# Unsplit float32 weights outside the first MLP, taps four a matmul from shifted copies, and a second layer in token rows

### What is the reference?

```python
h = rms_norm(x, norm_g)
u = h @ w_in + b_in;  a, gate = split(u);  u = a * sigmoid(gate)
u = depthwise_conv(u, dw, 31 taps, causal) + dw_b
u = silu(layer_norm(u, ln_g, ln_b))
x = x + u @ w_out + b_out
x = x + square(relu(rms_norm(x, mlp_norm_g[0]) @ w_up[0])) @ w_down[0]
q, k, v = split(rms_norm(x, attn_norm_g) @ w_qkv + b_qkv)   # 16 heads, 2 key/value heads
logits = rms_norm(q) . rms_norm(k) / 8 + rel_bias, window of 128, one sink a head
x = x + softmax(logits) v @ w_o + b_o
x = x + square(relu(rms_norm(x, mlp_norm_g[1]) @ w_up[1])) @ w_down[1]
```

### Which lines change?

It rewrites most of the kernel. Only the first MLP keeps split weights and operands. Everywhere else a matmul reads the raw chunk as float32, so there is one matmul a product, one result, and no copy of a right half. The six buffers of the halves hold raw chunks before and after the first MLP; together with two in the place of the residual there are 17 places. The last places of a chunk are freed when its matmuls are done.

All 31 taps (32 with one zero) go to TensorE. The channels of `w_in` are permuted inside a tile, so that four on-chip DMAs on ScalarE's queue make from `glu` a `stack`: 32 channels at four shifts in the 128 partitions, for each of four quarters of the tile. A matmul with a 128x32 stationary operand then does four taps of 32 channels, and 8 groups of taps times 4 quarters make 32 matmuls of 192 columns a tile, the quarters at column positions 0, 32, 64 and 96 of the array. POOL makes the stationary operands.

In the second layer the stationary operand is 128x64 (the tokens), and the two halves of 1024 output columns go to partitions 0 to 63 and 64 to 127 of one bank. Results stay in token rows; they are turned by transposes. The scores' bias, the key mask and a bias for queries are loaded on ScalarE's queue, and a matmul with the identity puts the bias into PSUM ahead of the scores.

```diff
+QUARTER = 32
+SHIFTS = 4
+GROUPS = 8
-WIDE = 512
+WIDE = 1024
...
-PE_TAPS = [8] * (KT - 2) + [13, 15]
-SIDE_TAPS = [3] + [4] * (KT - 3) + [3, 5]
-DVE_TAPS = [TAPS - n - side for n, side in zip(PE_TAPS, SIDE_TAPS)]
...
+            for q in range(2):
+                ks = slice(q * KT // 2, (q + 1) * KT // 2)
+                sp.dma_start(XIN[:, ks, :], x_t[:, ks, :]).then_inc(x_landed[q], 16)
+                sp.dma_start(raw(0)[:, q * half:(q + 1) * half],
+                             w_all[0][:, q * half:(q + 1) * half]).then_inc(first_landed[q], 16)
...
+                elif before is not None and C_UP0 <= before < C_KV and PLACE[c] < RAW_RING:
+                    sp.wait_ge(*split_of(before))
+                elif before is not None:
+                    sp.wait_ge(tile_mm, used(before))
...
+            def plain(bank, c, j, k, operand, width, start, stop):
+                return pe.matmul(bank[:, 0:width], raw_pair(c)[:, k, j * P:(j + 1) * P], operand, start=start,
+                                 stop=stop)
...
+            def rows_product(c, bank, k0, operand, last):
+
+                landed(pe, c)
+                wide = raw(c)[:].rearrange("p (k n) -> p k n", k=KW)
+                for kk in range(KW):
+                    k = k0 + kk
+                    for h in range(2):
+                        mm = pe.matmul(bank[h * OWN:(h + 1) * OWN, :], operand[:, k, :],
+                                       wide[:, kk, h * 512:(h + 1) * 512], start=k == 0, stop=k == last)
+                    mm.then_inc(tile_mm, 1)
...
             def conv_taps(m):
                 pe.wait_ge(diag_done, m + 1)
-                pe.wait_ge(u_done, m + 1)
+                pe.wait_ge(stack_landed[m % 2], 16 * SHIFTS * (m // 2 + 1))
...
+                for g in range(GROUPS):
+                    for q in range(SHIFTS):
+                        mm = pe.matmul(PS[4 + m % 2][q * QUARTER:(q + 1) * QUARTER, 0:W], DG[m % 2][:, g, q, :],
+                                       STACK[m % 2][:, q, SHIFTS * g:SHIFTS * g + W], start=g == 0,
+                                       stop=g == GROUPS - 1, tile_position=(0, q * QUARTER))
...
+            pe.wait_ge(bias_done, 1)
+            pe.wait_ge(kv_scaled, 2)
+            pe.wait_ge(r_done, 2)
+            pe.wait_ge(rc_done, 1)
+            for i in range(4):
+                pe.matmul(PS[i][:, 0:2 * (W + 1)], IDENT,
+                          BIAS[:, 2 * i:2 * i + 2, :].rearrange("p j k -> p (j k)"), start=True, stop=False)
...
+            def stack(m):
+
+                act.wait_ge(u_done, m + 1)
+                if m >= 2:
+                    act.wait_ge(pe_conv, m - 1)
+                for s in range(SHIFTS):
+                    act.dma_start(STACK[m % 2][s * QUARTER:(s + 1) * QUARTER],
+                                  U[m % U_RING][:, s:s + STK]).then_inc(stack_landed[m % 2], 16)
...
+            for e in range(2):
+                src = bass.AP(scratch.tensor, e * RV + P - 1 + WINDOW - (W - 1),
+                              [[1, OWN], [2 * RV, PAIRS], [1, W]])
+                act.dma_start(BIASR[e * OWN:(e + 1) * OWN], src).then_inc(bias_in, 16)
+            act.dma_start(KEY_MASK[:], key_mask).then_inc(bias_in, 16)
+            act.dma_start(BQ[:], b_q_rows).then_inc(bias_in, 16)
...
+            def diagonals(m):
+
+                if m >= 2:
+                    pool.wait_ge(pe_conv, m - 1)
+                pool.tensor_tensor(
+                    out=DG[m % 2][:].rearrange("p g q c -> p (g q) c"),
+                    in0=DW[:, m * GROUPS * SHIFTS:(m + 1) * GROUPS * SHIFTS].unsqueeze(2).broadcast_to(
+                        [P, GROUPS * SHIFTS, QUARTER]),
+                    in1=QUARTER_MASK.unsqueeze(1).broadcast_to([P, GROUPS * SHIFTS, QUARTER]),
+                    op=ALU.mult).then_inc(diag_done, 1)
```

More of the change, by code:

```diff
@@ L399, in product, with raw_pair @@
[L399 to L409 removed]
+            def raw_pair(c):
+                return raw(c)[:].rearrange("p (k n) -> p k n", k=KT)
@@ L538, in wide_products @@
-            def wide_products(c, bank, first, last, operand):
-                wh, wl = wide_chunk(c)
-                pe.wait_ge(*split_of(c))
-                for kk in range(KW):
-                    k = first + kk
-                    pe.matmul(bank[:], operand[:, k, :], wh[:, kk, :], start=k == 0, stop=False)
-                    mm = pe.matmul(bank[:], operand[:, k, :], wl[:, kk, :], start=False, stop=k == last)
-                    if kk % 2 == 1:
-                        mm.then_inc(tile_mm, 1)
@@ new lines, in _ @@
+            plain_by_k(C_KV, PS[0:2], A1, W, lambda k: pe.wait_ge(a1_done, k + 1))
+            stats = [(0, (sq_sum, 3)), (KT - 2, (sq_done, 3 * KT - 1)), (KT - 1, (sq_done, 3 * KT))]
+            for n, (k, wait) in enumerate(stats):
+                pe.wait_ge(*wait)
+                for h in range(2):
+                    mm = pe.matmul(PS[3][h * OWN:(h + 1) * OWN, 0:2], SQ[:, k, WINDOW:W], ONES[:, 0:2], start=n == 0,
+                                   stop=n == 2)
+            mm.then_inc(stat_mm, 1)
@@ new lines, in _ @@
+                    if kh == 0 and g == 0:
+                        pe.wait_ge(xr_squared, 1)
+                        pe.matmul(PS[1][:, 0:1], TOK_ONES, RC[:, 4:5], start=True, stop=True).then_inc(r2_mm, 1)
+                    if kh == 1 and g >= 1:
+                        turn_hidden(g - 1)
+            for kh in range(HT // KW):
+                if kh % 4 == 0:
+                    pe.wait_ge(h1_done, kh // 4 + 1)
+                rows_product(C_DOWN1 + kh, PS[0], kh * KW, H1, HT - 1)
+                if kh == 1:
+                    turn_hidden(FF // WIDE - 1)
@@ new lines, in _ @@
+            for m in range(KT):
+                gate(m)
+                stack(m)
+                if m == LN_FIRST + 1:
+                    hi_of_chunk(C_UP0)
+                    act.wait_ge(mean_mm, 1)
+                    act.activation(MU[:], PS[6][:, 0:W], ACT.Copy, scale=1.0 / (LN_FIRST * P)).then_inc(mean_done, 1)
+                if m == LN_FIRST + 2:
+                    hi_of_chunk(C_UP0 + 1)
+                    for e in range(4):
+                        deviation_square(e)
+            act.preload_act_table(ACT.Sqrt)
```

1353 lines of the change are left out of this document (554 added, 799 removed).

### What did one profiled run look like?

One profiled execution on the slowest core, in us unless ns is written; L12 is line 12 of the kernel. 1 busy time (PEld: TensorE's weight loads), 2 busy tenths in 40 slices (PEclk: granted clock), 3 DMA queues, 4 the chain that ended last, 5 costly groups with the idle time before them and its releaser, 6 DMA issues.

```text
span 494.2 us, 5969 instructions; the slowest of 8 cores (489.4 to 494.2 us)
## 1 busy us (share of the span) xinstructions
PE 386.1 (78%) x2144; PEld 348.9 (71%) x2144; DVE 405.1 (82%) x544; ACT 275.9 (56%) x428; POOL 254.6 (52%) x192
## 2 busy tenths in 40 slices
PE   0887477594739999999999999975578767975775
PEld 0786477593629899999999999964546656764544
DVE  1959999999985799889866666689766799999993
ACT  3687444477245656656655455462455856756660
POOL 1168555658583938444320000095165767657990
PEclk9999579887757999999999999998779999889997
DMA  8998222202202466766674856897348797886000
GB/s 226 335 346 319 85 87 85 85 3 85 85 0 86 171 202 227 255 219 212 251 255 171 266 212 205 275 271 290 110 149 263 284 303 251 277 281 212 0 5 17
DMA packets 14462, 92.14 MB, mean 186 GB/s; under 512 B 1584, under 2 KB 3168, under 8 KB 3552
## 3 DMA queue, kind: packets, MB, share of 16 engines
q1 hardware_dynamic: 14288, 91.58, 54.0%
q10 hardware_dynamic: 144, 0.18, 0.2%
HBM read 91.47 MB, written 0.29 MB: 186 GB/s over the span
## 4 chain that ended last, share of the span: by engine, by line
DVE 49%; PE 36%; ACT 7%; issue 4%; DMA 2%; POOL 1%; DVEq 0%; ACTq 0%; POOLq 0%
PE bank L403 21%; DVE w_lo L367 17%; PE bank L405 9%; DVE conv L999 9%; DVE conv_b L999 8%; ACT w_hi L360 5%; DVE operand L679 2%; DVE hidden L1245 2%; PE bank L544 2%; DMA w_raw<-in_w_all 2%; PE bank L545 2%; DVE relu_squared L1241 1%; DVE q_blocks L1137 1%; DVE sum L1122 1%; ACT operand L675 1%
## 5 line engine op out<-in xcount | busy, mean ns | idle before, releaser
L367 DVE TENSOR_TENSOR w_lo<-w_raw,w_hi 128x1024 fp32r<-128x1024 f32 (+1 forms) x95 | 153.8, 1639 | 44.2 <-ACT w_hi L360 44.1
L367 POOL TENSOR_TENSOR w_lo<-w_raw,w_hi 128x512 fp32r<-128x512 f32 (+3 forms) x77 | 148.5, 1951 | 66.2 <-ACT w_hi L360 65.8
L360 ACT ACTIVATE w_hi<-w_raw 128x2048 fp32r<-128x2048 f32 x76 | 144.3, 1906 | 41.1 <-PE bank L405 23.0
L403 PE MATMUL bank<-operand,w_hi 128*128 128x384 f32 (+1 forms) x400 | 123.3, 375 | 18.2 <-DVE operand L679 15.5
L405 PE MATMUL bank<-operand,w_lo 128*128 128x192 f32 (+1 forms) x400 | 103.0, 258 | 0.0
L403 PEld LDWEIGHTS bank<-operand,w_hi 128*128 128x128 f32 x400 | 76.8, 192 | 21.6 <-DVE w_lo L367 14.6
L405 PEld LDWEIGHTS bank<-operand,w_lo 128*128 128x128 f32 x400 | 78.0, 195 | 0.0
L403 PE MATMUL bank<-hidden,w_hi 128*128 128x384 f32 x256 | 73.5, 362 | 0.0
L405 PE MATMUL bank<-hidden,w_lo 128*128 128x192 f32 x256 | 64.0, 250 | 0.0
L438 PE MATMUL bank<-glu,diag 128*128 128x192 f32 x152 | 36.9, 414 | 21.6 <-issue 20.8
L1341 POOL TENSOR_TENSOR hidden<-relu_squared,hidden 128x192 fp32r<-128x192 f32 x32 | 33.4, 1055 | 37.9 <-ACT hidden L802 37.8
(11 more groups left out here) (178 smaller groups left out, 646.4 us busy)
## 6 DMA issues: line engine op xcount, KB each, us to landing
w_raw<-in_w_all SPq DMA_DIRECT2D x76, 1024.0 KB, 6.2
w_raw_in_operand<-in_w_all SPq DMA_DIRECT2D x3, 1024.0 KB, 6.6
w_raw_in_residual<-in_w_all SPq DMA_DIRECT2D x3, 1024.0 KB, 7.1
w_raw_in_scores<-in_w_all SPq DMA_DIRECT2D x2, 1024.0 KB, 7.5
w_raw_in_squares<-in_w_all SPq DMA_DIRECT2D x1, 1024.0 KB, 6.3
residual<-in_x_t SPq DMA_DIRECT2D x2, 444.0 KB, 9.9
probs_turned<-bias_scratch SPq DMA_DIRECT2D x2, 384.0 KB, 6.7
consts<-in_consts SPq DMA_DIRECT2D x1, 335.0 KB, 13.0
```

Source lines behind the costliest of these rows:

```text
L360: act.activation(WH[c % SPLIT_RING][:], RAW[PLACE[c]][:], ACT.Copy).then_inc(w_hi_done, 1)
L367: ins = eng.tensor_tensor(out=WL[c % SPLIT_RING][:, first:end], in0=RAW[PLACE[c]][:, first:end], in1=WH[c % SPLIT_RING][:, first:end].bitc ...
L403: pe.matmul(bank[:, 0:2 * width], wh[:, kk, js], operand.rearrange("p h t -> p (h t)"), start=start, stop=False)
```

### How long did it take before?

| | |
|---|---|
| runs, all cores | 495.5, 496.1, 496.25 us, median 496.1 |
| the profiled execution | span 494.2 us on the slowest core (489.4 to 494.2) |
| TensorE matmuls busy | 386.1 us, 78% |
| VectorE busy | 405.1 us, 82% |
| ScalarE busy | 275.9 us, 56% |
| POOL busy | 254.6 us, 52% |
| DMA | 92.14 MB, mean 186 GB/s |

### What was predicted before the run?

VectorE was taken to bound the convolution and second layer, TensorE the first MLP (unchanged). 494.2 us less 11.8 (first stage) and 36.3 (second layer) gave 446.1, with the median's 1.9 offset 448; 8-in-10 range 390 to 490.

### What happened to the run time?

New time over old: 0.8885, so faster.

The changed kernel takes 441.9 us in the median of four runs (440.2 to 453.8), beside 496.1 of before on the same chip: ratio 0.8885, 95% interval 0.8832 to 0.8937, so 11.2% faster. In some runs, here that of 453.8 us, cores of one die or of both ran at a lower clock and took longer; such runs are left out of the ratios and of the medians from here on, which makes the changed kernel 440.8 us, and where no other run exists (one kernel of experiment 1) the spans of the other cores are given. The forecast was 448.

A forecast was written before the change was run, and what follows sets the result against it.

The forecast's parts named there:

- the two waits on DMA: First stack lands at 38 us with TensorE idle from about 22; second layer's bias lands at about T+40, holding up attention.
- A steady tile: Convolution: 11.4 us a tile, 6.1 for the products of a later tile plus 5.3 for taps.
- the waits for the last two stacks: End of the convolution: only a wait of 1.5 us, for the last tile's stack.
- the price of the taps: Convolution: side-by-side matmuls halve the one-after-another time whatever the number of positions, 5.3 us a channel tile.
- rival (b): All four column positions work at once: taps 2.7 us a tile, convolution ends at 106.5, kernel takes 432 us; chance 0.14.
- Rival (a): Matmuls go one after another: taps 10.7 us a tile, kernel takes 553 us, slower than before; chance 0.20.
- The start: Convolution's start: first gated tile ready at 21.7 us, first stack landed and first taps started at 38.
- the turn of 0.47: DMA engines alternate one 8 KB weight row (0.39 us) and one small row (0.08): 0.47 us per small row.
- the 0.08 for a small row: A small DMA row's share of a turn, taken from 1024 rows landing in 6.7 us, 64 an engine.
- The queue step: Weights' backlog delays ScalarE's small transfers row by row: first stack takes about 16 us with issue, scores' bias 37 us.
- Rival (c): DMA queues don't hold up the small transfers: stack at 25, bias at T+13, kernel takes 401 us; chance 0.19.
- the way from the bias to the output products: Second layer, T+43.6 to T+65.3: bias matmuls 5.4 us, transposes 1.7, copy 0.6, chain from the scores 14.

The follow-up runs named there:

- experiment 1: Changed kernel with only the tap matmuls reordered: quarter after quarter, counted cores span 461.5 to 468.7 us; two column positions in turn, 447.2 us.
- Experiment 6: Changed kernel with four of ScalarE's five first loads moved to SyncE's queue, behind x and chunk 0: 438.9 us, ratio to before 0.8845.
- experiment 2: Changed kernel with every weight chunk after the first loaded by two DMAs, rows of 4 KB instead of 8: 434.7 us, ratio to before 0.877.
- experiment 3: Changed kernel with the scores' bias loaded on the weights' queue, 419.7 us, or on ScalarE's queue at the start of the first MLP's down projection, 414.8 us.
- experiment 5: Changed kernel with weight chunks 4 to 15 held back by SyncE until stacks have landed: 443.0 us, ratio to before 0.8929.
- Experiment 4: Changed kernel with the halves of the first MLP's first two chunks made behind the last gated tile: 431.1 us, ratio to before 0.8701.

### Why the prediction held, and where it did not

The direction, the place of the gain and the two waits on DMA came as forecast, and 448 lies 6 us from the median. That the sum is so close is in part luck, as errors of both signs cancel. A steady tile is 2.45 us shorter than forecast, some 12 us over five. But the first taps started 8.7 us late and the waits for the last two stacks were 11.2 us longer, and the convolution ended 8.7 us late. LayerNorm and the output projection were 7.7 us shorter than forecast, which brought the first MLP back to within 1 us of its place. What is left of the difference is the second layer, 7.8 us shorter.

T is the start of the second layer, 306.2 us in the profiled execution.

| step | forecast | measured |
|---|---|---|
| taps of a tile, full clock | 5.3 | 2.81 |
| a 512 product in token rows | 0.44 | 0.44 (16 in 7.09) |
| first gated tile done | 21.7 | 26.8 |
| first, second taps start | 38, 53 | 46.7, 61.2 |
| steady tile | 11.4 | 8.95 |
| waits for the last stacks | 1.5 | 7.56 + 5.12 |
| convolution's end | 122 | 130.7 |
| LayerNorm, output projection | 8.0, 28 | 6.1, 22.2 |
| first MLP: start, length | 158, 148.1 | 159.0, 147.2 |
| second layer: queries done | T + 16 | T + 15.1 |
| bias matmuls start | T + 43.6 | T + 44.8 |
| output products start | T + 65.3 | T + 59.4 |
| second layer's end | T + 140 | T + 132.2 |

**The step that failed** is the price of the taps: "the second waits for the first and holds up everything behind it ... That halves the time whatever the number of positions". In the trace the records start four at a time within some 20 ns, and the next four some 163 ns later, so the second record of a matmul holds nothing up. Experiment 1 shows that the divisor is the number of positions in turn. For two positions both rules give the same, which is why the second layer's products came out at 0.44. The true price is that of rival (b); its time of 432 did not come, as the waits were longer than it assumed. Rival (a) has nearly the price that a program with the same matmuls in another order pays, 10.7 us a tile for 8.73, but not its time: experiment 1 by quarter is 28 us slower than the changed kernel and still faster than before, since the products in token rows kept their pairs.
The Trainium skill (TensorE: Matmul & The Clock Gate, Part 3) gives a measured 2.38 for three column tiles beside each other; the whole tiles of experiment 1 give 1.83 for two and 3.11 for four, so trace and table agree. It also has matmuls start and end strictly in program order; the starts at the borders of experiment 1 differ from that by 0.48 us. What I had worked out from that page's sentence on weight loads, one after another, the trace contradicts: these column tiles share all their rows and yet run together, 2.81 us a tile instead of 10.7.

**The start.** The first gated tile came 5 us late, in part at least because of x. Before, x was in by 12.0 us, while VectorE still made the first low half; here it is in at 15.0, and nothing hides it. I had not asked what would be late next. Experiment 6, with x in at 12.4, won 2.0 of the 5; the rest is open. The first stack then took 19.9 us from its issue, not 16: the turn of 0.47 was right for the bias (37.2 us forecast as 37), too small by a quarter for the four stacked copies, beside which 1.3 rows of weights went to one of theirs (6.18 MB from 26.8 to 46.7 us beside 576 rows). The parts of the turn were not right either: the 0.08 for a small row doesn't follow from its row (6.7 us by 64 is 0.10), and in the changed kernel's records such a row takes 0.036 and one of weights 0.309 in the median.

**The queue step was right** in that the weights hold up the small transfers, and experiments 2, 3 and 5 show it three ways: shorter rows beside the transfer shorten it, and without a backlog beside them the bias's DMAs of 384 KB land after 7.0 us instead of 25.3, and the first stack some 5 us after its first issue instead of 19.9. Row by row in turn holds nearly for the bias (1.1 to one), not for the first stack (1.3) nor for rows of 4 KB (1.5). Rival (c) had the right cure and the wrong state: the transfers are small, but the queues do hold them up.
The Trainium skill (DMA: Bandwidth & Descriptors, Queues, rings and completion order) has each engine go round its queues packet by packet; that fits experiment 2, where both queues moved all along and half the row gave 0.7 of the time.

**The waits at tiles 6 and 7** were in no step. I had counted VectorE's work per tile, 1.7 us, and called it hidden; its order was not looked at. Experiment 4 shows the cause: 9.7 us for one edit of order.

**Second layer.** The products after attention took nearly what was forecast, 72.8 us for 74.7; the way from the bias to the output products took 14.6 us where I had 21.7. That term was mis-sized, above all its chain from the scores to the output products, 8.6 us (357.03 to 365.59) where I had 14. So was the output projection: I added 2.9 us to a stage of 25.1 in which TensorE had been idle for 2.6 and at a granted clock of 0.82; the unsplit products fill their 22.2 us, at 0.93.

### What carries over to other kernels?

Put matmuls of different column positions next to each other in the program, as many positions as there are: a step costs 0.325 us with one, two or four of them, and the same matmuls in another order cost three times as much. A small DMA on a second queue isn't small while the first queue has a backlog of long rows: place it ahead of the backlog, or hold the backlog back. An engine that is busy a fifth of a stage can still set its end through the order of its work, and a wait that is removed ahead of such an order is only paid later, so such edits are to be tried together.

### What did the runs show of the hardware that was not expected?

Float32 matmuls of 128x32 in 192 columns, at the full clock, take 0.325 us a step whether one, two or four column positions are in turn, and at the border from one position to the next TensorE starts the new one 0.62 us early. 128 rows of 2 KB and 1152 of 768 bytes were in 37.2 us after the last issue beside weights in rows of 8 KB, 26.0 beside rows of 4 KB; 1.1 rows of weights went to one of them in the first case, 1.5 in the second. Eight bias records took 4.75 us after 29.7 us of idle time and 2.76 without it, with a granted clock of 0.55, near the lower of its two levels, from 345 to 356 us of the changed kernel.
